# Experts of a mixture in 64-row blocks, two blocks side by side on TensorE, with unsplit fp32 weights

**Profile.** One profiled execution on the slowest core, in us unless ns is written; L12 is line 12 of the kernel. 1 busy time (PEld: TensorE's weight loads), 2 busy tenths in 40 slices (PEclk: granted clock), 3 DMA queues, 4 the chain that ended last, 5 costly groups with the idle time before them and its releaser, 6 DMA issues. The chain is left out here.

```text
span 2835.4 us, 43384 instructions
## 1 busy us (share of the span) xinstructions
PE 2639.3 (93%) x18366; PEld 2156.6 (76%) x18366; DVE 1815.0 (64%) x2228; ACT 1260.4 (44%) x1683; POOL 226.2 (8%) x161
## 2 busy tenths in 40 slices
PE   8989999999999999999999999968887888799996
PEld 6767878888888778788888787756666666688885
DVE  6765455454579864554545667446657465799996
ACT  4454343232356642332323433344433334688884
POOL 1001010000000010100000200011011001132321
PEclk9999999999999999999999999979999989899998
DMA  4223322222221132232323352320210333899995
GB/s 167 80 89 108 104 83 95 96 97 95 98 75 60 60 104 90 74 104 89 104 89 104 106 202 95 140 69 14 39 23 19 100 123 132 320 384 377 376 379 215
DMA packets 94720, 367.37 MB, mean 130 GB/s; under 512 B 31808, under 2 KB 37056, under 8 KB 60736
## 3 DMA queue, kind: packets, MB, share of 16 engines
q1 hardware_dynamic: 84736, 339.94, 34.1%
q0 software_dynamic: 9792, 24.66, 2.6%
HBM read 347.77 MB, written 38.80 MB: 136 GB/s over the span
## 5 line engine op out<-in xcount | busy, mean ns | idle before, releaser
L552 PE MATMUL bank<-xg_hi,w_hi 128*128 128x512 f32 x1504 | 596.7, 397 | 12.0 <-DVE xg_lo L574 12.0
L552 PE MATMUL bank<-xg_lo,w_hi 128*128 128x512 f32 x1504 | 586.1, 390 | 0.0
L552 PE MATMUL bank<-xg_hi,w_lo 128*128 128x512 f32 x1504 | 586.1, 390 | 0.0
L539 DVE TENSOR_TENSOR w_lo<-w_raw,w_hi 128x2048 fp32r<-128x2048 f32 x165 | 378.7, 2296 | 194.5 <-ACT w_hi L535 194.4
L535 ACT ACTIVATE w_hi<-w_raw 128x2048 fp32r<-128x2048 f32 x165 | 314.3, 1906 | 229.4 <-PE bank L552 206.3
L552 PEld LDWEIGHTS bank<-xg_hi,w_hi 128*128 128x128 f32 x1504 | 282.7, 188 | 77.3 <-DVE w_lo L539 11.9
L552 PEld LDWEIGHTS bank<-xg_lo,w_hi 128*128 128x128 f32 x1504 | 282.8, 188 | 63.8 <-issue 5.8
L552 PEld LDWEIGHTS bank<-xg_hi,w_lo 128*128 128x128 f32 x1504 | 282.7, 188 | 59.2
L3213 DVE TENSOR_TENSOR w_lo<-e_w_raw,w_hi 128x2048 fp32r<-128x2048 f32 x77 | 174.5, 2285 | 10.1 <-ACT w_hi L3018 10.1
L3018 ACT ACTIVATE w_hi<-e_w_raw 128x2048 fp32r<-128x2048 f32 x77 | 147.7, 1918 | 28.8 <-PE bank L552 28.8
L552 PE MATMUL bank<-f_h_hi,w_hi 128*128 128x512 f32 x384 | 151.3, 394 | 0.0
(11 more groups left out here) (498 smaller groups left out, 5256.2 us busy)
## 6 DMA issues: line engine op xcount, KB each, us to landing
w_raw<-stream SPq DMA_DIRECT2D x165, 1024.0 KB, 4.9
e_w_raw<-expert_rows SPq DMA_DIRECT2D x63, 1024.0 KB, 9.1
w_raw<-expert_rows SPq DMA_DIRECT2D x33, 1024.0 KB, 8.3
y_rows<-e_y_row SPq DMA_DIRECT2D x39, 512.0 KB, 8.5
p_spill<-p_stage SPq DMA_DIRECT2D x36, 256.0 KB, 2.2
na_bias<-bias_na SPq DMA_DIRECT2D x32, 160.0 KB, 5.1
mix_gate<-p_spill SPq DMA_DIRECT2D x16, 256.0 KB, 2.8
rw_rkv<-p_spill SPq DMA_DIRECT2D x12, 256.0 KB, 4.5
```

Of the source, the lines that this page charges most:

```text
L539: V.tensor_tensor(ring(m)["lo"][m % SLOTS][:, :], ring(m)["raw"][m % RAW][:, :], ring(m)["hi"][m % SLOTS][:, :].bitcast(F32), ALU.subtract ...
L552: return T.matmul(out_ap, lhsT, rhs, start=first, stop=last, skip_group_check=True)
```

**Starting point.**

- runs: 2838.64, 2838.11, 2836.29 us
- span of the profiled execution: 2835.4 us
- PE busy: 2639.3 us (93%)
- DVE / ACT busy: 1815.0 us (64%) / 1260.4 us (44%)
- mean DMA rate over the span: 130 GB/s (367.37 MB)
- busy tenths of the 16 DMA engines, last 6 slices of 40: 8 9 9 9 9 5
- rate in those slices: 320 384 377 376 379 215 GB/s
- splitting an expert's unit (L3018 on ACT, L3213 on DVE): 1918 ns and 2285 ns each
- first weight load of the experts issued: 2396.14 us
- last of the stage's matmuls, before the final gathers: about 2805 us

**Reference program.**

```python
def hierarchical_moe(h, w_rg, b_rg, w_re, b_re, w_gate_e, w_up_e, w_down_e):
    ...
    weights = p_group * jax.nn.softmax(top_val, axis=-1)
    expert_id = g_sel[:, None] * EXPERTS_PER_GROUP + top_idx
    combine = jnp.sum(jax.nn.one_hot(expert_id, N_EXPERTS, dtype=jnp.float32) * weights[..., None], axis=1)
    y = jnp.zeros_like(ht)
    for e in range(N_EXPERTS):
        he = jax.nn.silu(ht @ w_gate_e[e]) * (ht @ w_up_e[e])
        y = y + combine[:, e:e + 1] * (he @ w_down_e[e])
    return y.reshape(B, T, D)
```

**Patch.** Blocks have 64 rows, and there are 16 spare ones: 48 blocks, walked as 24 pairs. The two blocks of a pair use the two halves of the array's output columns: each matmul has 64 stationary columns and 512 moving ones and writes 64 partitions of the bank. The splits are gone: raw fp32 weights and fp32 activations go straight into fp32 matmuls. The freed memory of the split ring becomes raw buffers, 16 in all, each reloaded once TensorE has read its unit. A pair gathers and stores 128 rows.

```diff
+CAP = 64
-SPARE = 2 * S // P - 1
+SPARE = 2 * S // CAP
 BLOCKS = N_EXPERTS + SPARE
+PAIRS = BLOCKS // 2
...
-    RAWS = RAW + WIDE
+    RAWS = WIDE + RAW + 2 * SLOTS + 4
...
+    for j in range(SPARE // 2):
+        e_order += [2 * j, 2 * j + 1, N_EXPERTS // 2 + j]
     e_units = []
+    for k in range(PAIRS + 1):
+        if k < PAIRS:
+            e_units += [(2 * e_order[k] + s, half) for half in range(2) for s in range(2)]
         if k >= 1:
+            e_units += [(2 * e_order[k - 1] + s, 2) for s in range(2)]
...
     def sp_experts(Y):
-        Y.wait_ge(*normed(8))
+        Y.wait_ge(*pe_mix.at("mix_x", KT - 1))
...
         Y.wait_ge(*w_lo.at(router_unit))
-        for m in range(RAWS):
+        for m in range(WIDE + RAW + 2 * (SLOTS - 1)):
             sp_load_expert(Y, m)
+        Y.wait_ge(*pe_e.at("router"))
+        for m in range(WIDE + RAW + 2 * (SLOTS - 1), RAWS):
+            if e_units[m][0] < N_EXPERTS:
+                sp_load_expert(Y, m)
         Y.wait_ge(*act_e.at("row", KT - 1, 3))
         for t in range(4):
             Y.dma_start(h_rows[t * P:(t + 1) * P, :], row_of(t, slice(0, D))).then_inc(*h_store.mark(t))
...
     def pe_gate_up(T, k):
-        i = k % 2
         b = take_bank(T, ("e_gate", k), dve_e, "he", k)
-        for half, m in enumerate(gate_at(k)):
-            T.wait_ge(*e_lo.at(m))
-            T.wait_ge(*dve_e.at("h_lo", k, half))
-            hi, lo = [z[:, :].rearrange("p (k c) -> p k c", k=4) for z in (e_hi_of(m), e_lo_of(m))]
+        for half in range(2):
+            ms = gate_at(k, half)
+            for m in ms:
+                T.wait_ge(*raw_landed(m))
+            T.wait_ge(*(act_e, dve_e)[half].at("h_turned", k, half))
             for c in range(4):
                 kt = 4 * half + c
-                matmul(T, b[:, :], e_h_hi[:, i, kt, :], hi[:, c, :], kt == 0, False)
-                matmul(T, b[:, :], e_h_hi[:, i, kt, :], lo[:, c, :], False, False)
-                mm = matmul(T, b[:, :], e_h_lo[:, i, kt, :], hi[:, c, :], False, kt == KT - 1)
+                for m, rows in zip(ms, side_rows):
+                    mm = matmul(T, b[rows, :], e_h_turned[:, k % 2, kt, rows],
+                                e_raws[m % RAWS].rearrange("p (k c) -> p k c", k=4)[:, c, :], kt == 0, kt == KT - 1)
             mm.then_inc(*pe_e.mark("gate", k, half))
...
     def pe_down(T, k):
...
             for c in range(2):
-                matmul(T, b[:, :], e_he_hi[:, i, c, :], hi[:, c, cols], c == 0, False)
-                matmul(T, b[:, :], e_he_hi[:, i, c, :], lo[:, c, cols], False, False)
-                mm = matmul(T, b[:, :], e_he_lo[:, i, c, :], hi[:, c, cols], False, c == 1)
+                for m, rows in zip(ms, side_rows):
+                    mm = matmul(T, b[rows, :], e_he_turned[:, k % 2, c, rows],
+                                e_raws[m % RAWS].rearrange("p (k c) -> p k c", k=2)[:, c, cols], c == 0, c == 1)
...
-    def act_use(A, m):
...
-    def dve_use(V, m):
...
+    def pool_use(G, ms):
+        for m in ms:
+            n = m + RAWS
+            if n < len(e_units) and e_units[n][0] >= N_EXPERTS:
+                G.wait_ge(*unit_read(m))
+                pool_load_spare(G, n)
```

More of the change, by code:

```diff
@@ L159, in _expert_consts @@
          "token": p[:, None] + P * np.arange(4)[None, :],
-         "place": np.broadcast_to(np.arange(P), (P, P)), "block_id": np.broadcast_to(np.arange(BLOCKS), (P, BLOCKS)),
+         "place": np.broadcast_to(np.arange(CAP), (P, CAP)), "block_id": np.broadcast_to(np.arange(BLOCKS), (P, BLOCKS)),
          "tile_seg": np.broadcast_to(np.arange(P) % 4 != 0, (P, P))}
@@ L421, in build @@
         mix_z_hi, mix_z_lo = sb(ph, "mix_z_hi", [P, KT, S], F32R), sb(ph, "mix_z_lo", [P, KT, S], F32R)
+    second_half.close()
     with ExitStack() as ph:
+        e_over_ring = sb(ph, "e_over_ring", [P, 4 + RAW + 2 * SLOTS, UNIT])
         e_rcol = sb(ph, "e_rstd_col", [P, 4])
@@ L426, in build @@
         e_c = sb(ph, "e_constants", [P, n_ec])
-        e_wide = sb(ph, "e_w_raw", [P, WIDE, UNIT])
         e_h_row = sb(ph, "e_h_row", [P, ROWS_AHEAD, D])
@@ L430, in build @@
             e_place = sb(under, "e_at_place", [P, 8, P])
-        e_h_hi, e_h_lo = sb(ph, "e_h_hi", [P, 2, KT, P], F32R), sb(ph, "e_h_lo", [P, 2, KT, P], F32R)
+        e_h_turned = sb(ph, "e_h_turned", [P, 2, KT, P])
         e_y_row = sb(ph, "e_y_row", [P, 2, D])
+        e_wide = sb(ph, "e_w_raw", [P, WIDE, UNIT])
         e_he = sb(ph, "e_he", [P, 2, D_EXPERT])
[L434 to L437, removed]
+        e_he_turned = sb(ph, "e_he_turned", [P, 2, 2, P])
+        e_small = sb(ph, "e_routing", [P, 1440])
+        e_index = sb(ph, "e_index", [P, 8 + PAIRS + 3 * SPARE], U32)
     def ring(n):
@@ L482, in build @@
     e_const_load = dma_line("e_loads")
-    RAWS = RAW + WIDE
+    RAWS = WIDE + RAW + 2 * SLOTS + 4
     e_raw_load = [dma_line(f"e_raw_load{i}") for i in range(RAWS)]
     e_spare_load = [dma_line(f"e_spare_load{i}") for i in range(RAWS)]
-    e_hi, e_lo = line("e_hi_rounded"), line("e_lo_left")
     h_store = dma_line("h_rows_store")
@@ L2775, in build @@
     e_order = []
[L2776 to L2779, removed]
+    for j in range(SPARE // 2):
+        e_order += [2 * j, 2 * j + 1, N_EXPERTS // 2 + j]
     e_units = []
-    for k in range(BLOCKS + 1):
-        if k < BLOCKS:
-            e_units += [(e_order[k], 0), (e_order[k], 1)]
+    for k in range(PAIRS + 1):
+        if k < PAIRS:
+            e_units += [(2 * e_order[k] + s, half) for half in range(2) for s in range(2)]
         if k >= 1:
-            e_units += [(e_order[k - 1], 2)]
-    e_raws = [z[:, :] for z in ring2["raw"]] + [e_wide[:, i, :] for i in range(WIDE)]
+            e_units += [(2 * e_order[k - 1] + s, 2) for s in range(2)]
+    last_slots = [(n_units - 1 - i) % SLOTS for i in range(SLOTS)]
+    e_raws = [e_wide[:, i, :] for i in range(WIDE)] + [e_over_ring[:, 4 + i, :] for i in range(RAW)]
+    e_raws += [e_over_ring[:, 4 + RAW + part * SLOTS + i, :] for i in reversed(last_slots) for part in range(2)]
+    e_raws += [e_over_ring[:, i, :] for i in range(4)]
     router_unit = place[("router", 0)]
@@ L2808, in build @@
     r_of_block = e_spread[:, 512:512 + 8 * BLOCKS].rearrange("p (i b) -> p i b", i=8)
-    r_at_place = e_place[:, :, :]
+    r_at_place = e_place[:, :, :].rearrange("p a b -> p (a b)")[:, 0:8 * CAP].rearrange("p (i r) -> p i r", i=8)
     r_count, r_blocks, r_ended, r_begun = piece(32), piece(32), piece(32), piece(32)
     r_slot_f, r_owner = piece(8), piece(SPARE)
-    e_slot, e_table = e_index[:, 0:8], e_index[:, 8:8 + BLOCKS]
-    e_w_index = e_index[:, 8 + BLOCKS:8 + BLOCKS + 3 * SPARE].rearrange("p (b u) -> p b u", u=3)
+    e_slot, e_table = e_index[:, 0:8], e_index[:, 8:8 + PAIRS]
+    e_w_index = e_index[:, 8 + PAIRS:8 + PAIRS + 3 * SPARE].rearrange("p (b u) -> p b u", u=3)
     def flat(ap):
@@ L2826, in row_of, with gate_at @@
         return (e_y_row if t < 2 else e_h_row)[:, t % 2, cols]
-    def gate_at(k):
-        return (3 * k - 1, 3 * k) if k else (0, 1)
+    def gate_at(k, half):
+        first = 4 + 6 * (k - 1) if k else 0
+        return first + 2 * half, first + 2 * half + 1
     def down_at(k):
[L2833 to L2841, removed]
+        first = 4 + 6 * k + (4 if k + 1 < PAIRS else 0)
+        return first, first + 1
     def raw_landed(m):
@@ L2846, in unit_read @@
     def unit_read(m):
-        k = e_order.index(e_units[m][0])
+        k = e_order.index(e_units[m][0] // 2)
         return pe_e.at("down", k, 1) if e_units[m][1] == 2 else pe_e.at("gate", k, e_units[m][1])
[L2851 to L2855, removed]
     def sp_load_expert(Y, m):
@@ L2861, in sp_load_expert, with sp_use @@
         Y.dma_start(e_raws[m % RAWS], expert_rows[row:row + P, :]).then_inc(*e_raw_load[m % RAWS].mark(m))
[L2863 to L2866, removed]
+    def sp_use(Y, ms):
+        for m in ms:
+            n = m + RAWS
+            if n < len(e_units) and e_units[n][0] < N_EXPERTS:
+                Y.wait_ge(*unit_read(m))
                 sp_load_expert(Y, n)
     def sp_experts(Y):
-        Y.wait_ge(*normed(8))
+        Y.wait_ge(*pe_mix.at("mix_x", KT - 1))
         Y.dma_start(e_c[:, :], econsts).then_inc(*e_const_load.mark("constants"))
@@ L2878, in sp_experts @@
             Y.dma_start(h_rows[t * P:(t + 1) * P, :], row_of(t, slice(0, D))).then_inc(*h_store.mark(t))
[L2879 to L2883, removed]
+        for k in range(PAIRS + 1):
+            if k < PAIRS:
+                for half in range(2):
+                    sp_use(Y, gate_at(k, half))
             if k >= 1:
@@ L2887, in sp_experts @@
                 Y.wait_ge(*dve_e.at("y", k - 1))
-                Y.dma_start(y_rows_at[:, e_order[k - 1], :], e_y_row[:, (k - 1) % 2, :]).then_inc(
+                row = P * e_order[k - 1]
+                Y.dma_start(y_rows[row:row + P, :], e_y_row[:, (k - 1) % 2, :]).then_inc(
                     *y_store[(k - 1) % 2].mark(k - 1))
@@ L2902, in pe_rows_of_tile @@
```

(148 more changed lines are left out.)

**Outcome.** Run time went down by 2.9%.

The changed kernel takes 2754.95 us (2752.91 to 2756.09, 4 runs), the one before 2837.27 us in the same comparison: a ratio of 0.971, 95% interval 0.9696 to 0.9724, about 82 us faster. The forecast was 2803 us, so the way was right and the size was not: 34 us were forecast.

A forecast was written before the change was run, and what follows sets the result against it. It took TensorE and the DMA engines to bound the expert stage before, and the transfers after: 42 + 17 - 10 - 25 = 24 us, raised to about 35 as units run faster than row gathers; 2803 us, range 2770 to 2832.

The forecast's parts named there:

- the two column halves overlap: Expert stage matmuls: the two halves run together, about 0.11 us a record, half of what 0.86 us a full-width matmul implies.
- the slower outcome that the prediction had named: Expert stage: without overlap for 512-column fp32 matmuls a pair takes 20.6 + 1.1 us, about 2990 us; chance of slower 0.09.
- The pace of a pair: TensorE in the expert stage: 10.3 us of matmuls and about 1.1 us of transposes, 11.4 us a pair.
- So the transfers set the end: Expert stage: with TensorE lighter and the splits gone, the DMA transfers at 377 GB/s decide when the stage ends.
- TensorE's own saving: Expert stage on TensorE: 39 blocks taking 368 us become 24 pairs taking 274 us.
- 42 us for fewer rows: Expert stage transfers: gathered and stored rows fall to 12.6 MB each way, 16 MB less, saving about 42 us.
- 17 us for earlier loads: Routing, ahead of the expert stage: sixteen buffers instead of six load six more units, 6 MB, early, saving 17 us.
- The 25 us for three experts with more than 64 rows: Expert stage transfers: each such expert costs three more real units, 3.1 MB or 8.3 us; three guessed, 25 us lost.
- The 10 us for the h rows' store behind six more early loads: Ahead of the expert stage: the store of the h rows queues behind the extra early loads, losing some 10 us.

**Why the direction was right and the size was wrong.**

Forecast were 2803 us, a gain of 34 us; measured were 2755 us after 2837 us, a gain of 82 us. The main cause is the pace of TensorE in the expert stage: 39 blocks at 9.47 us (369 us) became 24 pairs at 12.0 us (288 us). With half the bytes of each reloaded weight unit the kernel before stayed at 2836.9 us and the changed one at 2754.1 us, so the transfers set neither pace.

- **That the two column halves overlap was right.** The prediction read it from 16 side-by-side matmul records of 256 columns that took 1.95 us in the kernel before. With both blocks put on one half a pair took 22.3 us and the kernel 3001 us, which is the slower outcome that the prediction had named, at 2990 us. The Trainium skill, "TensorE: Matmul & The Clock Gate", section "Why this matters for your kernels", says that small matmuls whose outputs lie in distinct column groups run at the same time (its own case has three groups of 32 columns). By that rule the halves overlap, and the trace agrees: 10.6 against 20.9 us for the same 48 records.
- **The pace of a pair was nearly right.** Forecast were 11.4 us, measured are 12.0: 10.6 us of matmuls for 10.3, and 1.4 us of transposes for 1.1. Over 24 pairs this is 14 us that TensorE saved less than was worked out for it.
- **"So the transfers set the end" failed.** This is the step that spoiled the sum: the prediction took the transfers, not TensorE, for what ends the stage. TensorE's own saving was worked out, 368 - 274 = 94 us, and then put aside for a sum of bytes: 42 us for fewer rows and 17 us for earlier loads. The reason was a DMA share of 0.99 at 377 GB/s. But 377 GB/s was what TensorE's pace asked for, not what the engines could do: 32 owned blocks of 4.2 MB and 7 idle ones of 1.05 MB are 142 MB, which over 369 us is 384 GB/s, or 367 without the six units loaded ahead. Single 5 us slices of the same stage moved 428 GB/s, and the changed kernel held 420. Bytes that nothing waits for cannot be counted as time: with 47 MB less the kernel before took 2836.9 us. The chain of waits of before, in which TensorE followed on TensorE through the stage, was the row to go by.
- **The 25 us for three experts with more than 64 rows, whose second block brings real weights, failed twice.** There was no such expert: the software queue's bytes are used up by the row gathers. With three spare blocks given an owner by hand the kernel took 2770.2 us, 15 us more in place of 25, as an estimated 7 to 10 us of transfers are hidden.
- **The 10 us for the h rows' store behind six more early loads was the right mechanism, but too much.** The store did take 10.3 us longer. The first gate matmul came only 3.5 us later than before, as it no longer waited 4.9 us for a split. With that store moved ahead of six loads the changed kernel took 2748.8 us, 6 us less.

With TensorE's terms alone the sum would have been 94 us less 10 us for the late start, 84 us; 82 us were measured. That nearness is luck in part: the stage became 84 us shorter and not 94, and began 3.5 us later and not 10, two errors that nearly cancel. But what made 34 us out of 82 was the choice of the resource whose terms were added.

Neither half of the change would stand by itself, as two estimates from these rows say. Unsplit fp32 in 39 full-width blocks would be 12 matmuls of 0.87 us and 1.1 us of transposes, 11.5 us a block and about 450 us of stage, 80 us more than before. 24 pairs with the splits kept would leave VectorE 144 units of 2285 ns, 329 us, and some 2.3 us of other work a pair, 55 us: 384 us against the 369 of before. Neither was tried. The gain comes when 24 pairs do the work of 39 blocks without the splits, and it holds only while the halves overlap.

**What to carry to other kernels.**

When two engines both look full, take the pace from the one that the chain of waits runs through, and work out what rate that pace asks of the other before calling the other a limit; halving its bytes is a cheap test. Where blocks are mostly empty rows, two half-width ones side by side cost about as much as one full-width one (10.6 us for an estimated 10.4), if the queue changes halves at least every second matmul. And what is loaded early delays the small transfer that the start waits for: here 6 us for six loads of 1 MB. Each early load is worth its price only as far as TensorE would wait without it: with eight buffers in place of sixteen, and eight early loads in place of twelve, the stage took 21 us longer.

**What the runs showed of the hardware.**

- The DMA share is no measure of room. At 377 GB/s it was 0.99, at 420 GB/s 1.02, and at 245 GB/s still 0.78; in the kernel before, 5 us slices with 275 and with 428 GB/s both had nine tenths. The Trainium skill, "DMA: Bandwidth & Descriptors", section "Where 436 GB/s comes from", gives 435 GB/s as the ceiling of the ports; that agrees with the 420 here. It also says that for transfers between HBM and SBUF the HBM side binds, at about 358 GB/s, half of what a stack gives two cores. With one core at work here it did not bind at 358: 420 GB/s were measured, and the measurement decides.
- Matmuls of the two halves need not strictly alternate. Runs of two a side cost almost nothing (3.63 for 3.58 us), runs of four cost a quarter (8.90 for 7.02 us), where strict order could have kept an overlap only at the seams between runs (29 slots of 0.435 us, 12.6 us, an estimate). In that run's timeline of TensorE the records of the next unit, whose output is in the other half, start between those of the unit ahead of it in the program:

```profile
2552.77 0.64 PE L554 MATMUL bank<-e_w_raw,e_h_turned 128*64 128x512 f32 x1
2553.19 0.59 PE L554 MATMUL bank<-e_over_ring,e_h_turned 128*64 128x512 f32 x1
2553.25 0.59 PE L554 MATMUL bank<-e_w_raw,e_h_turned 128*64 128x512 f32 x1
2553.62 0.59 PE L554 MATMUL bank<-e_over_ring,e_h_turned 128*64 128x512 f32 x1
```

  The Trainium skill, "TensorE: Matmul & The Clock Gate", section "The mechanism", says that matmuls start and end in program order; these records and the 8.90 us do not agree with it.
- The HBM line of the profile does not tell what an indirect load moved. The changed kernel, with 48 skipped unit loads, and the one with nine of them made real show the same bytes read, while their software queues moved 16.81 and 26.24 MB. The figure counts skipped units at full size: in the changed kernel the queues' reads (332.05 - 30.93 + 16.81 MB) and 48 units of 1.05 MB add up to it. Whether anything is read for a skipped row, no run shows.

```profile
HBM read 368.19 MB, written 30.93 MB: 145 GB/s over the span
```
